# Four of 24 modulation blocks ahead of the first norm, twenty between the tiles of the first projection

### What is the reference?

```python
mod_l = (jax.nn.silu(c) @ w_ada[layer] + b_ada[layer])[:, None, :]
mod_c = jax.nn.silu(c_ctx) @ w_ada[layer] + b_ada[layer]
sh1_l, sc1_l, g1_l, sh2_l, sc2_l, g2_l = jnp.split(mod_l, 6, axis=-1)
sh1_c, sc1_c, g1_c, sh2_c, sc2_c, g2_c = jnp.split(mod_c, 6, axis=-1)
h_l = modulate(x_l, sh1_l, sc1_l)          # rms_norm(x) * (1 + scale) + shift
h_c = modulate(x_c, sh1_c, sc1_c)
if layer % 2 == 0:
    y_l, y_c = even_mixer(h_l, h_c, w_in_e[i], ...)
...
x_l = x_l + g1_l * y_l
x_l = x_l + g2_l * conv_ffn(modulate(x_l, sh2_l, sc2_l), ...)
```

### What does the change do?

The four blocks that hold the first norm's shift and scale come ahead of it, in one stage with the setup and the norm, which now scales x by the root first and applies the modulation as soon as it is there. The other 20 blocks run in the projection stage: one after each tile's products, the last four after the last tile. A block's fold follows the next tile's products, and VectorE adds its bias then. The four chunks of two blocks are in flight. The row sums of these blocks take bank 6 and their folds bank 7, so the rotations of all projections with up to 256 rotated columns use two halves of bank 5. The gathers of the neighbour bias run on GpSimd during the projection, and its mask is added at the start of the following stage. The removed bodies of the setup and modulation stages stand in the kernel above and are left out here, as are the new signals.

```diff
 ROUND = 1.5 * 2.0 ** 23
 RING = 3
-ADA_RING = 5
+ADA_BLOCKS = 24
+ADA_FIRST = 4
+ADA_SLOTS = 8
 SLOT = 22 * P
 RING_WIDTH = SLOT
 UNITS = 3
...
         self.vals = sb("vals", 4 * D)
         self.scr = sb("scr", 12 * TT)
+    def open_modulation(self):
+        self.more = self.scratch.enter_context(self.nc.sbuf_tensor("ada_more", [P, 2 * 2048], F32))
+        self.rows = self.scratch.enter_context(self.nc.sbuf_tensor("ada_rows", [P, 2, 512], F32))
     def close_scratch(self):
         self.scratch.close()
...
     def load_chunk(self, sp, g):
         name, i, w = self.order[g]
         sp.dma_start(self.ring[:, g % RING, 0:w], self.dram[name][i]).then_inc(self.landed[g % RING].sem, 16)
+    def refill_one(self, sp, k, signal, value):
+        if self.chunk + k + RING < len(self.order):
+            sp.wait_ge(*signal.at(value))
+            self.load_chunk(sp, self.chunk + k + RING)
     def refill(self, sp, frees):
...
-def product_stage(m, items, frees):
+def product_stage(m, items, frees, prelude=None):
...
         @block.vector
         def _(dve):
+            if prelude:
+                prelude(m, dve)
             for i, (_, _, engine, take) in enumerate(items):
                 if engine == "vector":
                     dve.wait_ge(*m.product_ready.at(i + 1))
...
-def project_stage(m, tiles, frees, ones, inv_width, clear=()):
+def project_stage(m, tiles, frees, ones, inv_width, clear=(), ada=(), aside=None):
...
         t["normed"] = whole[:, i % 3, 0:t["cols"]] if t["split"] else t["out"]
     turned = [i for i in range(n) if tiles[i]["turn"]]
     nth = {i: k for k, i in enumerate(turned)}
+    rope_bank = lambda q, w: (m.bank[5][:, q % 2 * TOK:q % 2 * TOK + w] if w <= TOK else m.bank[5 + q % 2][:, 0:w])
+    row_bank, fold_bank = m.bank[6], m.bank[7]
+    during = [[b for b in ada if min(b - ada[0], n + 2) == i] for i in range(n + 3)]
     with nc.Block(no_gpsimd_drain=True) as block:
         @block.sync
         def _(sp):
-            m.refill(sp, [(m.product_ready, k) for k in frees])
+            if not ada:
+                m.refill(sp, [(m.product_ready, k) for k in frees])
+            else:
+                for i in range(n + 3):
+                    if i + 1 in frees:
+                        m.refill_one(sp, frees.index(i + 1), m.product_ready, i + 1)
+                    for b in during[i]:
+                        refill_ada(m, sp, b)
         @block.gpsimd
         def _(pool):
+            if aside:
+                aside(m, pool)
             for i, ap in enumerate(clear):
                 pool.memset(ap, 0.0).then_inc(m.cleared.sem, 1)
                 pool.wait_ge(*m.cleared.at(i + 1))
...
                 if i >= 3 and tiles[i - 3]["turn"]:
                     t, q = tiles[i - 3], nth[i - 3]
                     pe.wait_ge(*m.tile_normed.at(i - 2))
-                    if q >= 2:
+                    w = t["turn"][3]
+                    if w <= TOK and q >= 1:
+                        pe.wait_ge(*m.rope_done.at(q))
+                    elif q >= 2:
                         pe.wait_ge(*m.rope_done.at(q - 1))
-                    w = t["turn"][3]
-                    pe.matmul(m.bank[5 + q % 2][0:t["rows"], 0:w], t["turn"][0], t["normed"][:, 0:w],
+                    pe.matmul(rope_bank(q, w)[0:t["rows"], :], t["turn"][0], t["normed"][:, 0:w],
                               start=True, stop=True).then_inc(m.rope_ready.sem, 1)
+                for b in during[i]:
+                    if b > ada[0]:
+                        ada_fold(m, pe, b - 1, fold_bank)
+                    ada_rows(m, pe, b, row_bank)
+            if ada:
+                ada_fold(m, pe, ada[-1], fold_bank)
         @block.scalar
         def _(act):
...
                     act.activation(root[0:t["rows"], b, 0:t["cols"]], m.bank[3 + b][0:t["rows"], 0:t["cols"]],
                                    ACT.Sqrt, bias=m.c("eps", rows=t["rows"]), scale=inv_width)\
                        .then_inc(m.root_ready.sem, 1)
+                for b in during[i]:
+                    ada_copy(m, act, b, row_bank)
+            for b in during[n + 1] + during[n + 2]:
+                ada_copy(m, act, b, row_bank)
         @block.vector
         def _(dve):
             for i in range(n + 3):
+                for b in during[i - 1] if i else ():
+                    ada_add(m, dve, b, fold_bank)
                 if i < n:
                     t, b = tiles[i], i % 2
                     r, w = t["rows"], t["cols"]
...
                     dve.wait_ge(*m.rope_ready.at(q + 1))
                     three = lambda ap: ap.rearrange("p (g t) -> p g t", g=g)
                     wide = lambda ap: ap[0:r, :].unsqueeze(1).to_broadcast([r, g, TOK])
-                    dve.tensor_tensor(three(side[0:r, q % 2, 0:w]), three(m.bank[5 + q % 2][0:r, 0:w]),
+                    dve.tensor_tensor(three(side[0:r, q % 2, 0:w]), three(rope_bank(q, w)[0:r, :]),
                                       wide(sin), ALU.mult)
                     x = t["normed"]
                     m.vstep.step(dve, dve.tensor_tensor(three(x[:, 0:w]), three(x[:, 0:w]), wide(cos), ALU.mult))
...
                             if w < t["cols"]:
                                 last = dve.tensor_copy(o[lo:hi, w:], x[lo:hi, w:])
                     last.then_inc(m.rope_done.sem, 1)
+            for b in during[n + 2]:
+                ada_add(m, dve, b, fold_bank)
     m.product_ready.advance(n)
     m.squares_ready.advance(n)
...
+def ada_slot(m, c):
+    if c < 4:
+        return m.work[:, c * 2048:(c + 1) * 2048]
+    i = c % 4
+    return m.work[:, (4 + i) * 2048:(5 + i) * 2048] if i < 2 else m.more[:, (i - 2) * 2048:(i - 1) * 2048]
+def ada_landing(m, c):
+    return (m.ada_landed[c].sem, 16) if c < 4 else (m.ada_landed[4 + c % 4].sem, 16 * (c // 4))
+def load_ada(m, sp, b):
+    for c in (2 * b, 2 * b + 1):
+        sp.dma_start(ada_slot(m, c), m.dram["ada"][c]).then_inc(ada_landing(m, c)[0], 16)
+def refill_ada(m, sp, b):
+    if b + 2 < ADA_BLOCKS:
+        sp.wait_ge(*m.row_ready.at(b + 1))
+        load_ada(m, sp, b + 2)
+def ada_rows(m, pe, b, bank):
+    for k in range(KT):
+        c = 2 * b + k // 4
+        if k % 4 == 0:
+            pe.wait_ge(*ada_landing(m, c))
+        q = 32 * (k % 4)
+        last = pe.matmul(bank[q:q + 32, :], m.silu[:, k, :], ada_slot(m, c)[:, k % 4 * 512:(k % 4 + 1) * 512],
+                         start=(k < 4), stop=(k >= 4))
+    last.then_inc(m.row_ready.sem, 1)
+def ada_copy(m, act, b, bank):
+    act.wait_ge(*m.row_ready.at(b + 1))
+    if b >= 2:
+        act.wait_ge(*m.mod_folded.at(b - 1))
+    act.activation(m.rows[:, b % 2, :], bank[:, :], ACT.Copy).then_inc(m.row_copied.sem, 1)
+def ada_fold(m, pe, b, bank):
+    pe.wait_ge(*m.row_copied.at(b + 1))
+    if b:
+        pe.wait_ge(*m.mod_ready.at(b))
+    for q in range(4):
+        at = 8 * b + 2 * q
+        last = pe.matmul(bank[:, at:at + 2], m.rows[:, b % 2, q * P:(q + 1) * P], m.c("fold"), start=True, stop=True)
+    last.then_inc(m.mod_folded.sem, 1)
+def ada_add(m, dve, b, bank):
+    dve.wait_ge(*m.mod_folded.at(b + 1))
+    one = 1.0 if b % 12 in (2, 3, 8, 9) else 0.0
+    dve.scalar_tensor_tensor(out=m.mod[:, 4 * b:4 * b + 4, :],
+                             in0=bank[:, 8 * b:8 * b + 8].rearrange("p (i s) -> p i s", s=2), scalar=one,
+                             in1=m.p("b_ada", 4 * b, 4).unsqueeze(2).to_broadcast([P, 4, 2]),
+                             op0=ALU.add, op1=ALU.add).then_inc(m.mod_ready.sem, 1)
...
+def first_stage(m, gain, shift):
     nc = m.nc
     early = m.vals[:, 0:1024]
     table, pad = m.vals[0:8, 1024:1536], m.vals[0:56, 1536:1664]
     lam = m.small[0:64, 36:38]
+    sq = m.scr[:, 0:2 * TT].rearrange("p (b t) -> p b t", b=2)
+    root, rstd = m.scr[:, 2 * TT:3 * TT], m.scr[:, 3 * TT:4 * TT]
+    fold_bank, norm_bank = m.bank[4], m.bank[5]
     with nc.Block(no_gpsimd_drain=True) as block:
         @block.sync
         def _(sp):
+            sp.dma_start(m.par[:, :], m.dram["par"]).then_inc(m.par_landed.sem, 16)
+            sp.dma_start(m.x[:, :, :].rearrange("p k t -> p (k t)"), m.dram["x"]).then_inc(m.x_landed.sem, 16)
+            sp.dma_start(m.con[:, :], m.dram["con"]).then_inc(m.con_landed.sem, 16)
+            for b in range(ADA_FIRST):
+                load_ada(m, sp, b)
+            sp.dma_start(early, m.dram["early"]).then_inc(m.early_landed.sem, 16)
+            for g in range(RING):
+                m.load_chunk(sp, g)
+            for b in range(2, ADA_FIRST):
+                refill_ada(m, sp, b)
         @block.gpsimd
         def _(pool):
+            pool.memset(m.silu[:, :, :], 0.0).then_inc(m.silu_cleared.sem, 1)
             pool.memset(pad, 0.0).then_inc(m.rpb_cleared.sem, 1)
             pool.wait_ge(*m.rpb_cleared.at(1))
             pool.dma_start(pad[:, 48:79], m.dram["rpb"]).then_inc(m.rpb_loaded.sem, 16)
             pool.wait_ge(*m.rpb_loaded.at(16))
             pool.wait_ge(*m.table_ready.at(1))
```

(126 more changed lines are left out.)

### Where does the old version spend its time?

The page is one execution under the profiler, slowest core; times in us unless marked ns, Lnnn a source line. Parts: engine busy times, 40 slices in busy tenths (PEclk is TensorE's granted clock), DMA queues, the critical chain, the costliest instruction groups (busy, mean ns, idle before and its releaser), DMA issues. The chain is left out here.

```text
span 2536.0 us, 30643 instructions
## 1 busy us (share of the span) xinstructions
PE 2194.7 (87%) x11838; PEld 1726.1 (68%) x11838; DVE 1301.4 (51%) x1920; ACT 936.3 (37%) x1444; POOL 23.8 (1%) x42
## 2 busy tenths in 40 slices
PE   2788988888999996966899887879989789999998
PEld 0233434766888874845799762769989768788886
DVE  0003533536534525334676317556646568877885
ACT  0012103724323312121554212644434246666674
POOL 3000000000000000000000000000000000000000
PEclk8578989998999998977999997889999889999999
DMA  9990101012322321302355240035534248888884
GB/s 286 317 410 34 66 33 67 1 67 83 118 80 93 125 78 55 117 0 83 133 182 199 85 152 33 18 101 182 212 119 167 100 171 311 303 290 292 294 307 184
DMA packets 53079, 377.25 MB, mean 149 GB/s; under 512 B 6449, under 2 KB 9521, under 8 KB 11249
## 3 DMA queue, kind: packets, MB, share of 16 engines
q1 hardware_dynamic: 48272, 367.71, 40.4%
q0 software_dynamic: 2624, 6.04, 1.1%
q10 hardware_dynamic: 2080, 2.10, 0.3%
HBM read 370.84 MB, written 4.98 MB: 148 GB/s over the span
## 5 line engine op out<-in xcount | busy, mean ns | idle before, releaser
L1698 DVE TENSOR_TENSOR own_w_low<-ring,own_w_high 128x1024 fp32r<-128x1024 f32 (+1 forms) x240 | 308.7, 1327 | 49.2 <-ACT own_w_high L1630 48.4
L1630 ACT ACTIVATE own_w_high<-ring 128x1024 fp32r<-128x1024 f32 (+1 forms) x240 | 261.3, 1138 | 97.5 <-DMA ring<-in_down 41.2
L1967 PE MATMUL bank<-h_act,ring 128*128 128x256 f32 (+1 forms) x784 | 242.5, 468 | 34.8 <-PEq L314 23.2
L1967 PEld LDWEIGHTS bank<-h_act,ring 128*128 128x128 f32 x784 | 152.7, 196 | 118.3 <-issue 104.0
L738 PE MATMUL bank<-h_high_ffn,w_high_ffn 128*128 128x256 f32 x704 | 200.9, 285 | 19.1 <-DVE h_low_ffn L888 19.1
L739 PE MATMUL bank<-h_low_ffn,w_high_ffn 128*128 128x256 f32 x704 | 200.6, 285 | 0.0
L740 PE MATMUL bank<-h_high_ffn,w_low_ffn 128*128 128x256 f32 x704 | 200.4, 285 | 0.0
L731 DVE TENSOR_TENSOR w_low_ffn<-ring,w_high_ffn 128x1024 fp32r<-128x1024 f32 (+1 forms) x120 | 159.2, 1328 | 79.5 <-ACT w_high_ffn L728 79.5
L728 ACT ACTIVATE w_high_ffn<-ring 128x1024 fp32r<-128x1024 f32 (+1 forms) x120 | 136.8, 1141 | 153.9 <-PE bank L740 148.1
L441 DVE RECIPROCAL scr<-scr 128x512 f32<-128x512 f32 (+3 forms) x39 | 108.4, 2780 | 119.7 <-ACT scr L430 119.7
L738 PE MATMUL bank<-h_high_wide,w_high_wide 128*128 128x512 f32 x352 | 137.8, 391 | 14.7 <-DVE h_low_wide L1070 14.7
(11 more groups left out here) (322 smaller groups left out, 4468.1 us busy)
## 6 DMA issues: line engine op xcount, KB each, us to landing
ring<-in_up SPq DMA_DIRECT2D x132, 1024.0 KB, 4.9
ring<-in_down SPq DMA_DIRECT2D x48, 1408.0 KB, 6.1
work<-in_ada SPq DMA_DIRECT2D x48, 1024.0 KB, 10.1
ring<-in_in_e SPq DMA_DIRECT2D x12, 1024.0 KB, 4.9
ring<-in_in_c SPq DMA_DIRECT2D x12, 1024.0 KB, 4.8
ring<-in_up0a SPq DMA_DIRECT2D x11, 1024.0 KB, 4.9
ring<-in_up0b SPq DMA_DIRECT2D x11, 1024.0 KB, 4.9
ring<-in_in_o SPq DMA_DIRECT2D x10, 1024.0 KB, 4.8
```

Of the source, the lines that this page charges most:

```text
L1630: act.activation(s.w_high[:, c % BUFFERS, a * w:(a + 1) * w], m.slot(c)[:, a * w:(a + 1) * w], ACT.Copy)\
L1698: dve.tensor_tensor(s.w_low[:, c % BUFFERS, a * w:(a + 1) * w], m.slot(c)[:, a * w:(a + 1) * w], s.w_high[:, c % BUFFERS, a * w:(a + 1) * ...
L1967: last = pe.matmul(bank[:, 0:tokens], w[:, j * P:(j + 1) * P], m.h[:, j, 0:tokens], start=(j == 0), stop=(j == KT - 1))
```

### How long did it take before?

| what | before |
|---|---|
| median of 3 runs | 2538.18 us (2534.43 to 2545.14) |
| the profiled execution, its own time | 2537.88 us |
| its span | 2536.0 us |
| TensorE busy | 2194.7 us (87%) |
| VectorE busy | 1301.4 us (51%) |
| ScalarE busy | 936.3 us (37%) |
| read from HBM | 370.84 MB, 148 GB/s over the span |
| modulation chunks | 48 of 1024 KB, 10.1 us each from issue to landing (median) |

### What did the forecast say?

It took loading 48 modulation chunks of 1 MB as the bound until the projection, then TensorE. Terms -162 + 51 + 9 + 17 = -85 us turned 2538 into 2453 us, 2432 to 2482 eight times in ten.

### Did it help?

Change in run time: -3.3%.

| what | before | after |
|---|---|---|
| median | 2540.1 us (2534.43 to 2545.14, 4 runs) | 2456.63 us (2456.01 to 2458.93, 4 runs) |
| ratio | | 0.967, interval 0.9652 to 0.9687 |
| profiled span | 2536.0 us | 2455.0 us |

The kernel is 83.5 us faster; 2453 was forecast, in 2432 to 2482.

What follows compares the result with a forecast made beforehand.

Steps and rivals of the forecast that it cites:

- the projection's start: Before the projection: its first product comes near 48 us instead of a little after 210, 162 us earlier.
- a block between tiles: In the projection: two groups of eight MATMUL rows and a fold cost TensorE 3.2 us; sixteen blocks cost 51 us.
- TensorE stayed the limit: In the projection: with a period of about 11.3 us, TensorE and not the loads sets the pace.
- the four blocks behind the last tile: At the projection's end: two wait for loads of about 5 us each; 15.2 us become some 24, 9 more.
- waits for loads and a lower clock: In the projection: bias gathers may empty the two-block buffer once, and TensorE's clock starts lower and may dip; 17 us together.
- a single bank for the rotations: In the projection: costs nothing, since VectorE is done with a tile within the period.
- The way to the slow side: Short products and folds halve TensorE's clock for the whole projection, giving 2598 us; slower was given 0.02.
- The loads' need of 240 GB/s: Beside each projection tile: 2.6 MB of loads need 240 GB/s, under the 395 shown.
- The sum of 85 us: Whole kernel: -162 + 51 + 9 + 17 = -85 us, so 2538 becomes 2453.

### Why the time was right, and which steps of the prediction were not

The main cause of the 83.5 us: the first projection starts at 49.5 us instead of 210.2, and from there to the next stage takes 214.0 us instead of 140.6, 73.4 more, so that the next stage starts at 263.5 instead of 350.7. But this gain has two halves of about the same size, which the prediction did not separate.

- **Bias traffic out of the load phase.** In the kernel before, the store of a 2 MB table and 32 small gathers ran beside the modulation's loads: all transfers together moved 211 GB/s from 30 to 60 us, 262 from 60 to 100, and 410 from 110 to 190. With store, gathers and mask moved behind the norm and nothing else changed, the kernel before fell from 2536.6 to 2493.2 us, 43.4 less, with 418 GB/s in the load phase; with the store alone moved it fell by 26.2. The changed kernel with all 24 blocks put back ahead of the projection took 2496.0 us. So about 41 to 43 us came without any block between tiles.
- **Overlap.** From 2496.0 to 2456.6 us, 39.4 us, came from 20 blocks running between and behind the tiles. Ahead of the projection a block costs 118.2 / 20 = 5.9 us, and between tiles 2.84 us of TensorE.

The terms of the prediction, one by one:

- It put the projection's start 162 us earlier, near 48: it was 160.7, at 49.5. The size was right, but the step said that the phase was bound by loading 48 chunks, and took all of the 162 us as the effect of loading fewer of them first. With all 48 first and only the bias traffic moved, the start already fell from 210.2 to 168.8 us.
- It gave a block between tiles 3.2 us, 51 for sixteen: a block took 2.84 us, 45.4 for sixteen. Mis-sized: the rows of before show the block in three pieces, 1.06, 1.06 and 1.05 us; between tiles the 16 product rows take 1.92 us and the fold 0.95. TensorE stayed the limit in the steady stretch, as said, with 2.6 MB of loads in 10.56 us, 248 GB/s. The Trainium skill, "TensorE: Matmul & The Clock Gate", section "Why this matters for your kernels", says that products with few output rows run at the same time when their outputs go to different groups of 32 partitions, and gives 2.38 times for three. The trace agrees: 16 such rows take 1.92 us where 16 rows of full width take 7.03, 3.7 times for four groups.
- It gave the four blocks behind the last tile 9 us, with loads of about 5 us each for the last two to wait for: mis-sized, and by another path. From the start of the last tile's product to the next stage there are 35.9 us, and 22.2 before; of the 13.7 more, 2.8 are the sixteenth block, and 10.9 are left for the four, together with what the single bank costs here. TensorE waited only 1.2 us for a load there. The rest is the blocks' own work, which queues behind rotations that wait for VectorE (2.04 and 1.94 us), and two folds that wait for ScalarE's copy (0.72 us each).
- It gave waits for loads and a lower clock 17 us: 17.1, which is what is left of the 178.0 us between the first and the last tile's product after the 118.3 of before and 42.6 for fifteen blocks. Of this, 8.3 us are waits while the table was stored, and 4.1 us are one wait behind the gathers. The first product took 9.09 us, at a granted clock of 0.82 from 50 to 60 us, and the products behind the two stalls 8.86 and 8.34, where a steady one takes 7.13. The prediction named the small gathers as the likely cause; it was the store. With the store moved behind the projection all of those waits went, with the gathers still beside the tiles; but TensorE then waited 12.5 us more for the next weight chunk, and 2453.9 us isn't told apart from 2456.6. So the size of this term was luck.
- It said that a single bank for the rotations costs nothing, because VectorE is done with a tile within the period: this step was wrong. At a stage's end the last rotations follow each other closely, and each now waits until VectorE has finished the one before. The tail of the second layer's projection takes 16.5 us with one bank and 13.9 with two.
- The way to the slow side, TensorE at half clock for the whole projection, did not come: the granted clock was 1.00 in all stretches from 140 to 240 us, blocks included. Its price was also added up wrongly, as a block of 3.2 us doubled is 6.4 and not 5.7; with it that way comes to 2609 us and not 2598. The loads' need of 240 GB/s goes with a period of 10.9 us; with the 11.3 given it is 232.

The sum of 85 us is within 1.5 of the measured 83.5 partly by luck. Up to the next stage the kernel gained 87.2 us: the start was 1.3 us less than forecast and the four late blocks 1.9 dearer, but the sixteen blocks 5.6 cheaper. Behind it 6.2 us of that were lost again in the profiled execution, for which the sum had no term, which leaves 81.0 between the two spans; 83.5 is between the medians. Of the 6.2 us, 2.6 are the bank. What stays open: the others lie in the expert stages behind 1900 us, where kernels with the same instructions differed by 6 us in span, and no run here explains them.

### What carries over to other kernels?

Before hiding a load phase behind compute, ask what else is on the DMA engines in it: here half of the gain was to be had by moving one slow store and some gathers elsewhere, with no modulation block between the tiles. Price an overlapped piece by its cost on the engine that carries it (2.84 us a block here), and count what is left over behind the last tile (10.9 us for four). Price what other traffic runs beside the overlapped loads apart from that, once: moving ten blocks brought 13 us at the next stage and moving ten more 35, because both kernels paid 17 to 19 us for a store and gathers that ran beside the first tiles, and with that store moved away the same tiles took no longer than their blocks explain. And a store that nobody waits for still has a price wherever it is put, namely the first load that runs beside it.

### What did the runs show of the hardware?

The store of the table takes 46 to 54 us for its 2 MB in every kernel here. Where it ran beside products and no other load, the core moved 49 GB/s with a mean DMA share of 0.47. The 1 MB modulation chunks issued beside it, from 46 to 95 us of the changed kernel, took 21.4 us to land in one buffer and 27.1 in the other (medians); with the store moved behind the projection, they took 9.3 and 11.0 from 45 to 110 us, although the gathers ran there:

```profile
work<-in_ada SPq DMA_DIRECT2D x4, 1024.0 KB, 21.4
```

```profile
work<-in_ada SPq DMA_DIRECT2D x6, 1024.0 KB, 9.3
```

The Trainium skill, "DMA: Bandwidth & Descriptors", section "Rules for kernel authors", states that a transfer whose outermost dimension has fewer than 16 entries is confined to at most that many of the 16 DMA engines. This store's outermost dimension is 8, and the trace agrees with half of the engines busy (0.47); a store with its dimensions in the other order wasn't tried. I had also not expected that 32 gathers with packets of 256 bytes could run beside the projection without a single wait for a chunk, at 225 and 257 GB/s in all from 60 to 80 us, with the store moved away and two blocks of loads ahead of them.
